# Weight loads of a hybrid decoder layer issued ahead of the first tile, through eight staging buffers

## The chip, the cores and the metric

The kernel runs on all 8 cores of one Trainium2 chip, one program per core. Time is the device time of the slowest core in microseconds; less is better. Each core has five engines, each with an instruction stream of its own that it takes strictly in order: PE (matmul), DVE (vector), ACT (activation), POOL (GpSimd) and SP (which here only issues DMAs). They meet through semaphores.

## The reference

One layer of a decoder trunk and a final RMSNorm, for a prompt of 2048 tokens and 16 short sample sequences of 8 tokens per core:

```python
h = rms_norm(x, norm_g)
q, f, i, z_a, u, v, z_b = split(h @ w_in, 7)              # 1024 -> 3584, seven groups of 512
forget = lb + (1 - lb) * sigmoid(f); logf = log(forget); k = 1 - forget
o_a, state = hgrn2_chunked(silu(q), logf, k, i, s0)       # S_t = diag(f_t) S_{t-1} + k_t v_t^T
o_a = rms_norm(o_a) * silu(z_a)
v_n = layer_norm(gelu(v))
o_b = gelu(u) * (causal W_s mixing of v_n within 128 tokens + b_s) * silu(z_b)
out = rms_norm(x + concat(o_a, o_b) @ w_out)              # 1024 -> 1024
```

Outputs are the normed rows, the recurrent states of both groups and the normed v rows of the last chunk. All arrays arrive in fp32.

## The kernel before, in words

Each core takes one prompt (16 tiles of 128 tokens) and one sample tile. The prompt is worked in "macro tiles" of two tiles (256 tokens); the order (`MT_ORDER`, L972) is macro tile 0, then the sample tile, then macro tiles 1 to 7. Per macro tile there are three kinds of work, each a Python generator that emits instructions at trace time:

- `gen_xn` (L545): loads 128 rows of x, norms them (ACT square sum, POOL power and scale), transposes them on PE and copies them to `hT` (DVE).
- `gen_proj` (L583): the projection, group by group, F, Q, ZA, ZB, U, V, I. PE multiplies into one of three rotating PSUM banks and ACT evacuates with the group's function. Between groups stands elementwise preparation of the recurrence: `kk` (DVE) and `Ln` (ACT) after F, the running sum (scan) `bb` on DVE after Q, the exponentials `E1` and `bb` (ACT) and the products `Qt`, `Kt`, `Kh` (POOL) after ZB. V has a layer norm (DVE statistics, POOL power, ACT `vhat`); I is copied to `Vt` by DVE (L751).
- `gen_Hf` and `gen_Hb` (L761, L911): the recurrence, the mixing and the output projection with `w_out`, one round behind the projection.

A loop over rounds (L1008) interleaves, one step each, the projection of round r, the recurrence of round r-1 and the norm of round r+1. What this interleaving emits first is also what each engine runs first.

The weights, 56 blocks of `w_in` and 16 of `w_out`, each 128x512 in fp32 (256 KB), are loaded once, during round 0. `load_w` (L483) issues one DMA on SP into a staging buffer and one conversion to bf16, which for `w_in` also multiplies by `norm_g`. The staging buffers are the four halves of `xres` (L480), and the conversions alternate, ACT for even blocks (L498, L496) and DVE for odd ones (L492, L490). The loads of F and Q stand ahead of the first projection (`prefetch_w(2)`, L597); each later group is emitted after the first evacuation of an earlier group (L614); `w_out` is emitted after the whole projection of round 0 (L753 to L756). A load waits for the conversion that read its buffer before, four loads back.

Order is kept by a small tracker, `Sched`: an operation names the `Buf` objects that it reads and writes. A write waits for the last write and for every reader since then; a read waits for the last write (L64 to L76). A wait stands in the engine's own stream, so that everything behind it on that engine waits too. The buffers `res` (L323) serve the constants' preparation at the start and the output rows later; between the two they are unused.

Of the kernel before, what the change touches and what calls it, by code (L numbers as in the profile page):

```python
# [10 lines left out]
AF = mybir.ActivationFunctionType  # L11
# [168 lines left out]
def build_nc():  # L180
# [39 lines left out]
    with ExitStack() as es:  # L220
# [23 lines left out]
        Bxres = [Buf("xres%d" % i) for i in range(2)]  # L244
        Bwst = [Buf("wst%d" % i) for i in range(4)]
        xn = [sb("xn%d" % i, [128, D], BF16) for i in range(1)]
# [130 lines left out]
        sem_xr = [S.dmasem("xres%d" % i) for i in range(2)]  # L377
        sem_w = [S.dmasem("wst%d" % i) for i in range(4)]
        sem_y = [S.dmasem("y%d" % i) for i in range(2)]
# [99 lines left out]

        wst = [xres[0][:, 0:512], xres[0][:, 512:1024], xres[1][:, 0:512], xres[1][:, 512:1024]]  # L480
        wcnt = [0]

        def load_w(src_ap, dst_ap, Bdst, scale_ap):  # L483
            k = wcnt[0] % 4
            wcnt[0] += 1
            S.dma("sp", sem_w[k], lambda e, sem, k=k, src_ap=src_ap: e.dma_start(out=wst[k], in_=src_ap).then_inc(sem, 16),
                  writes=[Bwst[k]])
            if wcnt[0] % 2 == 0:
                if scale_ap is None:
                    S.op("dve", lambda e, k=k: e.tensor_copy(dst_ap, wst[k]), reads=[Bwst[k]], writes=[Bdst])  # L490
                else:
                    S.op("dve", lambda e, k=k: e.tensor_scalar(dst_ap, wst[k], scale_ap, None, ALU.mult),  # L492
                         reads=[Bwst[k], Bcols], writes=[Bdst])
            else:
                if scale_ap is None:
                    S.op("act", lambda e, k=k: e.activation(dst_ap, wst[k], AF.Copy), reads=[Bwst[k]], writes=[Bdst])  # L496
                else:
                    S.op("act", lambda e, k=k: e.activation(dst_ap, wst[k], AF.Copy, scale=scale_ap),  # L498
                         reads=[Bwst[k], Bcols], writes=[Bdst])

# [82 lines left out]
        def gen_proj(m, first=False):  # L583
# [7 lines left out]

            def prefetch_w(k):
                if first:
                    for g in W_ORDER[wpos[0]:wpos[0] + k]:
                        ensure_w(g)
                    wpos[0] += k
            prefetch_w(2)  # L597

# [35 lines left out]

            for h in range(4):
                S.op("dve", lambda e, h=h: e.tensor_scalar(kkv[:, h, :], Tv[:, h, :], lncol[:, h, 2:3], lncol[:, h, 3:4], ALU.mult, ALU.add),
                     reads=fT(h) + [Bcols], writes=fkk(h))
            for h in range(4):
                S.op("act", lambda e, h=h: e.activation(Tv[:, h, :], Tv[:, h, :], AF.Ln, scale=lncol[:, h, 0:1], bias=lncol[:, h, 1:2]),  # L639
                     reads=fT(h) + fkk(h) + [Bcols], writes=fT(h))  # L640

# [3 lines left out]

            if prompt:
                S.op("dve", lambda e: e.tensor_tensor_scan(bb[:].rearrange("p h t -> p (h t)"), resetP[:], Tt[:].rearrange("p h t -> p (h t)"),  # L647
                                                          0.0, ALU.mult, ALU.add), reads=BT + [Bconst], writes=Bbb)
                bb4 = bb[:].rearrange("p h (j t) -> p h j t", j=2)
                S.op("dve", lambda e: e.tensor_copy(rcol[:], bb4[:, :, :, 63]), reads=Bbb, writes=[Brcol])  # L650
                S.op("dve", lambda e: e.tensor_scalar(nrcol[:], rcol[:], -1.0, None, ALU.mult), reads=[Brcol], writes=[Brcol])
            else:
                for h in range(4):
                    S.op("dve", lambda e, h=h: e.tensor_tensor_scan(bbv[:, h, :], resetS[:], Tv[:, h, :], 0.0, ALU.mult, ALU.add),
                         reads=BT + [Bconst], writes=Bbb)

# [7 lines left out]

            if prompt:
                S.op("act", lambda e: e.activation(ercol[mb][:], rcol[:], AF.Exp), reads=[Brcol], writes=[Bercol[mb]])
                for h in range(4):
                    for j in range(2):
                        sl = slice(128 * j, 128 * j + 128)
                        S.op("act", lambda e, h=h, j=j, sl=sl: e.activation(E1[:, h, sl], bb[:, h, sl], AF.Exp, bias=nrcol[:, h, j:j + 1]),  # L670
                             reads=[Bbb[2 * h + j], Brcol], writes=[BE1[2 * h + j]])
            else:
                S.op("act", lambda e: e.activation(E1v.rearrange("p h t -> p (h t)"), bbv.rearrange("p h t -> p (h t)"), AF.Exp),
                     reads=Bbb, writes=BE1)
            f2 = lambda a: a.rearrange("p h t -> p (h t)")
            E1g = E1v.rearrange("p h (j t) -> p h j t", t=G)
            if not prompt:
                S.op("dve", lambda e: e.tensor_copy(dcolS[:], E1g[:, :, :, G - 1:G].rearrange("p h j o -> p h (j o)")), reads=BE1, writes=[BdcolS])
            Qv, Kv, Khv = fm_view(Qt[mb], NT), fm_view(Kt[mb], NT), fm_view(Kh[mb], NT)
            S.op("pool", lambda e: e.tensor_tensor(f2(Qv), f2(qsv), f2(E1v), ALU.mult), reads=Bqs + BE1, writes=[BQt[mb]])  # L680
            if prompt:
                bbl = bb[:].rearrange("p h (j t) -> p h j t", j=2)[:, :, :, G - 1:G].rearrange("p h j o -> p h (j o)")
                S.op("act", lambda e: e.activation(dcol[mb][:], bbl, AF.Exp), reads=Bbb, writes=[Bdcol[mb]])  # L683

            if prompt:
                for h in range(4):
                    for j in range(2):
                        sl = slice(128 * j, 128 * j + 128)
                        S.op("act", lambda e, h=h, j=j, sl=sl: e.activation(bb[:, h, sl], bb[:, h, sl], AF.Exp, scale=-1.0, bias=rcol[:, h, j:j + 1]),  # L689
                             reads=[Bbb[2 * h + j], Brcol], writes=[Bbb[2 * h + j]])  # L690
            else:
                S.op("act", lambda e: e.activation(bbv.rearrange("p h t -> p (h t)"), bbv.rearrange("p h t -> p (h t)"), AF.Exp, scale=-1.0),
                     reads=Bbb, writes=Bbb)
            S.op("pool", lambda e: e.tensor_tensor(f2(Kv), f2(kkv), f2(bbv), ALU.mult), reads=Bkk + Bbb, writes=[BKt[mb]])
            S.op("pool", lambda e: e.tensor_tensor(Khv.rearrange("p h (j t) -> p h j t", t=G), Kv.rearrange("p h (j t) -> p h j t", t=G),
                                                  E1g[:, :, :, G - 1:G].to_broadcast([128, 4, NG, G]), ALU.mult),
                 reads=[BKt[mb]] + BE1, writes=[BKhat[mb]])

# [41 lines left out]
            for j, n in enumerate(tiles):  # L740
                bk = next_bank()
                vb = tidx(n) % 4

                def mmi(e, j=j, bk=bk):
                    last = None
                    for c in range(8):
                        last = e.matmul(banks[bk][:], hTm[:, c, 128 * j:128 * j + 128], w_in_sb[:, c, 512 * G_I:512 * G_I + 512],  # L747
                                        start=(c == 0), stop=(c == 7))
                    return last
                S.op("pe", mmi, reads=[BhTm[j]] + Bw_in[G_I], writes=[BK[bk]])  # L750
                S.op("dve", lambda e, bk=bk, vb=vb: e.tensor_copy(Vt[vb][:], banks[bk][:]), reads=[BK[bk]], writes=[BVt[vb]])  # L751
                yield
            if first:  # L753
                for g in W_ORDER:
                    ensure_w(g)
                ensure_w("out")  # L756

# [153 lines left out]
        def gen_Hb(n):  # L911
# [23 lines left out]
            for hf in range(2):  # L935
                bko = 7 if hf == 0 else 3

                def mm_out(e, hf=hf, bko=bko):
                    last = None
                    for c in range(8):  # L940
# [14 lines left out]
        def run(g):  # L955
            for _ in g:
                pass
# [121 lines left out]
```

## Time and profile before

| | |
|---|---|
| median of 2 runs | 707.3 us (706.41 to 708.19) |
| profiled execution | 706.48 us |
| its span, slowest core (core 5) | 703.8 us; the other cores 696.0 to 702.3 |
| granted TensorE clock, core 5 | 0.824 of full speed |
| busy share PE, PEld, DVE, ACT, POOL | 59%, 37%, 40%, 45%, 29% |
| DMA | 57.67 MB, mean 82 GB/s |

The page shows no engine above 60% busy over the whole span, so the time is set by chains of waits between engines, stage by stage. In the page's view of 40 slices, the DMA engines are most busy from about 35 to 160 us; that is the stretch in which the weights come in. From about 300 us on, the rounds repeat every 50 to 60 us.

### The profile page before, as it was taken

The page shows a single profiled execution, that of the slowest core. Times are in us where ns is not written, and L with a number is a line of the kernel's source. Part 1 is how long each engine was busy: PE and PEld are TensorE (multiplying, and loading weights), DVE is VectorE, ACT ScalarE, POOL GpSimd, SP SyncE. Part 2 cuts the span into 40 slices and gives each one's busy share as a digit, 9 for nine tenths or more (in the row PEclk, how much of TensorE's full clock was granted, in tenths as well). Part 3 has the DMA queues.
Part 4 walks back from the last instruction along what each step waited for, and adds up shares of the span by engine and source line. Part 5 has one row for each costly group of instructions (what it writes and reads, how often), then busy time and mean ns, then how long its engine had stood idle before and what let it go on. Part 6 is the DMA issues. An engine that isn't in the chain of part 4 may idle for free.

```text
span 703.8 us, 9608 instructions; the slowest of 8 cores (696.0 to 703.8 us)
## 1 busy us (share of the span) xinstructions
PE 413.4 (59%) x2832; PEld 263.8 (37%) x2832; DVE 283.7 (40%) x668; ACT 318.6 (45%) x690; POOL 201.9 (29%) x191
## 2 busy tenths in 40 slices
PE   0343535706486532477688668669759766864643
PEld 0232323306255311166356236326526623631221
DVE  0202233214664234443554356266264445536451
ACT  0012456425543722157537626735744653572231
POOL 0111001201440600022541442542444244144243
PEclk9999878765888855579989879979988988986667
DMA  4135755372033234440011012012112101001121
GB/s 123 6 119 162 227 178 180 121 214 85 0 104 92 62 104 119 110 146 31 27 65 61 31 61 91 30 61 90 31 60 68 49 7 60 31 31 46 60 75 60
DMA packets 41640, 57.67 MB, mean 82 GB/s; under 512 B 6893, under 2 KB 24949, under 8 KB 41590
## 3 DMA queue, kind: packets, MB, share of 16 engines
q1 hardware_dynamic: 41590, 57.07, 25.9%
q8 instruction: 23, 0.38, 0.2%
q14 instruction: 27, 0.22, 0.1%
HBM read 43.17 MB, written 13.89 MB: 81 GB/s over the span
## 4 chain that ended last, share of the span: by engine, by line
PE 24%; DVE 22%; ACT 20%; issue 14%; DMA 14%; SPq 2%; POOL 2%; DVEq 1%; POOLq 0%; ACTq 0%
PE bank L941 9%; DMA xres<-w_in 6%; PE bank L608 4%; PE bank L711 4%; DVE mixT L930 3%; ACT E L670 3%; ACT bb L689 3%; DVE Spb L806 2%; DVE vrs L723 2%; DVE bb L647 2%; DMA xres<-w_out 2%; ACT Tt L639 2%; ACT mixT L947 2%; ACT L700 2%; DMA xin<-xp 2%
## 5 line engine op out<-in xcount | busy, mean ns | idle before, releaser
L608 PE MATMUL bank<-hT,w_in_sb 128*128 128x256 bf16 (+1 forms) x1440 | 172.8, 282 | 43.3 <-ACT Tt L632 16.9
L608 PEld LDWEIGHTS bank<-hT,w_in_sb 128*128 128x128 bf16 x1440 | 141.7, 104 | 68.3 <-issue 45.4
L941 PE MATMUL bank<-w_out_sb,mixT 128*128 128x512 bf16 x272 | 87.3, 487 | 33.2 <-DVE t L903 26.3
L711 PE MATMUL bank<-w_in_sb,hT 128*128 128x512 bf16 x136 | 44.7, 488 | 29.3 <-ACT gu L700 27.6
L941 PEld LDWEIGHTS bank<-w_out_sb,mixT 128*128 128x128 bf16 x272 | 31.8, 120 | 79.5 <-issue 66.6
L944 DVE TENSOR_TENSOR res<-bank,xres 128x512 f32<-128x512 f32 x34 | 23.5, 692 | 77.3 <-PE bank L941 76.5
L747 PE MATMUL bank<-w_in_sb,hT 128*128 128x512 bf16 x136 | 45.2, 504 | 3.5 <-ACT gu L700 3.5
L947 ACT ACTIVATE mixT<-res 128x1024 bf16<-128x1024 f32 x17 | 17.9, 1054 | 60.7 <-DVE res L944 57.7
L951 POOL TENSOR_TENSOR res<-res,gf_bc 128x1024 f32<-128x1024 f32 x17 | 39.9, 2349 | 14.7 <-ACT res L950 14.7
L554 POOL TENSOR_SCALAR rsx<-ssx 128x1 f32<-128x1 f32 x17 | 3.5, 208 | 141.2 <-ACT xn L553 140.7
L863 DVE SCALAR_TENSOR_TENSOR s0buf<-s0buf,dcolS,bank 128x128 f32<-128x128 f32 x64 | 22.2, 347 | 50.7 <-PE bank L859 45.7
L492 DVE TENSOR_SCALAR w_in_sb<-xres,ngc 128x512 bf16<-128x512 f32 x28 | 16.2, 583 | 51.7 <-DMA xres<-w_in 51.7
L889 ACT ACTIVATE on<-bank,rso 128x128 bf16<-128x128 f32 x68 | 24.9, 367 | 26.5 <-POOL rso L543 21.7
L726 ACT ACTIVATE vhat<-gv,vrs 128x512 bf16<-128x512 f32 x17 | 13.8, 814 | 50.9 <-DVE vrs L723 40.9
L498 ACT ACTIVATE w_in_sb<-xres,ngc 128x512 bf16<-128x512 f32 x28 | 19.9, 720 | 37.6 <-DMA xres<-w_in 37.6
L680 POOL TENSOR_TENSOR Qt<-qs,E 128x1024 bf16<-128x1024 bf16 (+1 forms) x9 | 18.3, 2028 | 64.0 <-ACT dcol L683 64.0
L711 PEld LDWEIGHTS bank<-w_in_sb,hT 128*128 128x128 bf16 x136 | 15.1, 117 | 50.8 <-issue 44.4
L720 POOL TENSOR_TENSOR vrs<-vrs,mhalf 128x1 f32<-128x1 f32 x17 | 9.2, 542 | 85.6 <-DVE vrs L719 85.6
L543 POOL TENSOR_TENSOR rso<-rso,mhalf 128x4 f32<-128x4 f32 x17 | 17.4, 1022 | 56.5 <-DVE rso L542 56.5
L824 DVE SCALAR_TENSOR_TENSOR Sst<-Sst,dcol,bank 128x128 f32<-128x128 f32 x64 | 22.2, 347 | 25.2 <-PE bank L820 20.2
L812 PE MATMUL bank<-Spb,Qt 128*128 128x128 bf16 x64 | 10.2, 239 | 36.0 <-DVE Spb L806 36.0
L543 POOL TENSOR_TENSOR rsf<-rsf,mhalf 128x1 f32<-128x1 f32 x17 | 9.2, 542 | 77.1 <-DVE rsf L542 77.1
(117 smaller groups left out, 762.7 us busy)
## 6 DMA issues: line engine op xcount, KB each, us to landing
xres<-w_in SPq DMA_DIRECT2D x56, 256.0 KB, 3.7
xin<-xp SPq DMA_DIRECT2D x16, 512.0 KB, 4.1
xres<-xp SPq DMA_DIRECT2D x16, 512.0 KB, 3.8
yp<-res SPq DMA_DIRECT2D x16, 512.0 KB, 2.9
xres<-w_out SPq DMA_DIRECT2D x16, 256.0 KB, 4.0
s0buf<-s SPq DMA_DIRECT2D x16, 256.0 KB, 2.9
ss_o<-s0buf SPq DMA_DIRECT2D x16, 256.0 KB, 2.3
gf_bc<-fin_g SPq DMA_DIRECT2D x1, 512.0 KB
```

Of the source, the lines that this page charges most:

```text
L543: S.op("pool", lambda e: e.tensor_tensor(dst, dst, mhalf[:, 0:width], ALU.pow), reads=[Bdst, Bcols], writes=[Bdst])
L608: last = e.matmul(banks[bk][:, bl * NT:(bl + 1) * NT], w_in_sb[:, c, col0:col0 + 128], hTm[:, c, 0:NT], start=(c == 0), stop=(c == 7))
L670: S.op("act", lambda e, h=h, j=j, sl=sl: e.activation(E1[:, h, sl], bb[:, h, sl], AF.Exp, bias=nrcol[:, h, j:j + 1]), reads=[Bbb[2 * h + j ...
L711: last = e.matmul(banks[bk][:], hTm[:, c, 128 * j:128 * j + 128], w_in_sb[:, c, 512 * G_V:512 * G_V + 512], start=(c == 0), stop=(c == 7))
L747: last = e.matmul(banks[bk][:], hTm[:, c, 128 * j:128 * j + 128], w_in_sb[:, c, 512 * G_I:512 * G_I + 512], start=(c == 0), stop=(c == 7))
L824: S.op("dve", lambda e, h=h: e.scalar_tensor_tensor(Sst[:, hs(h)], Sst[:, hs(h)], dcol[mb][:, h, j:j + 1], banks[5][:, hs(h)], ALU.mult, A ...
L863: S.op("dve", lambda e, h=h, q=q, sbi=sbi, ubank=ubank: e.scalar_tensor_tensor(s0buf[sbi][:, hs(h)], s0buf[sbi][:, hs(h)], dcolS[:, h, q:q ...
L889: S.op("act", lambda e, h=h: e.activation(on[tb][:, hs(h)], banks[ob][:, hs(h)], AF.Copy, scale=rso[tb][:, h:h + 1]), reads=[BK[ob], Brso[ ...
L941: last = e.matmul(banks[bko][:], mixT[tb][:, c, :], w_out_sb[:, c, 512 * hf:512 * hf + 512], start=(c == 0), stop=(c == 7))
L944: S.op("dve", lambda e, hf=hf, bko=bko: e.tensor_tensor(res[tb][:, 512 * hf:512 * hf + 512], banks[bko][:], xres[tb][:, 512 * hf:512 * hf ...
L947: S.op("act", lambda e: e.activation(mixT[tb][:].rearrange("p c t -> p (c t)"), res[tb][:], AF.Square, accum_out=ssf[tb][:]), reads=[Bres[ ...
L951: S.op("pool", lambda e: e.tensor_tensor(res[tb][:], res[tb][:], gf_bc[:], ALU.mult), reads=[Bres[tb], Bconst], writes=[Bres[tb]])
```

## The change

Eight staging buffers replace four: the new four are the halves of `res[0]` and `res[1]`. The tracker gets `Bres[0]` as a second object for buffers 4 and 5, and `Bres[1]` for 6 and 7 (`Bwst_alias`): written by the load, read by the conversion. All conversions are on DVE. All 72 loads and conversions are emitted at the head of the first projection. In round 0 the preparation of the recurrence is put into functions (p1 to p4) that are emitted after the whole projection, `Vt` is copied by ACT, and the norm of the sample tile (`gX`) is emitted after the projection and no more interleaved with it. The other rounds emit what they did.

```diff
-        Bwst = [Buf("wst%d" % i) for i in range(4)]
+        Bwst = [Buf("wst%d" % i) for i in range(8)]
...
-        wst = [xres[0][:, 0:512], xres[0][:, 512:1024], xres[1][:, 0:512], xres[1][:, 512:1024]]
+        wst = [xres[0][:, 0:512], xres[0][:, 512:1024], xres[1][:, 0:512], xres[1][:, 512:1024],
+               res[0][:, 0:512], res[0][:, 512:1024], res[1][:, 0:512], res[1][:, 512:1024]]
+        Bwst_alias = {4: Bres[0], 5: Bres[0], 6: Bres[1], 7: Bres[1]}
...
         def load_w(src_ap, dst_ap, Bdst, scale_ap):
-            k = wcnt[0] % 4
+            k = wcnt[0] % 8
             wcnt[0] += 1
+            al = [Bwst_alias[k]] if k in Bwst_alias else []
             S.dma("sp", sem_w[k], lambda e, sem, k=k, src_ap=src_ap: e.dma_start(out=wst[k], in_=src_ap).then_inc(sem, 16),
-                  writes=[Bwst[k]])
-            if wcnt[0] % 2 == 0:
...
+                  writes=[Bwst[k]] + al)
+            if scale_ap is None:
+                S.op("dve", lambda e, k=k: e.tensor_copy(dst_ap, wst[k]), reads=[Bwst[k]] + al, writes=[Bdst])
             else:
...
+                S.op("dve", lambda e, k=k: e.tensor_scalar(dst_ap, wst[k], scale_ap, None, ALU.mult),
+                     reads=[Bwst[k], Bcols] + al, writes=[Bdst])
...
             def prefetch_w(k):
+                pass
+            deferred = []
+            if first:
+                for g in W_ORDER:
+                    ensure_w(g)
+                ensure_w("out")
+
+            def prep(fn):
                 if first:
-                    for g in W_ORDER[wpos[0]:wpos[0] + k]:
-                        ensure_w(g)
-                    wpos[0] += k
-            prefetch_w(2)
+                    deferred.append(fn)
+                else:
+                    fn()
...
+            def p1():
+                for h in range(4):
+                    S.op("dve", lambda e, h=h: e.tensor_scalar(kkv[:, h, :], Tv[:, h, :], lncol[:, h, 2:3], lncol[:, h, 3:4], ALU.mult, ALU.add),
+                         reads=fT(h) + [Bcols], writes=fkk(h))
+                for h in range(4):
+                    S.op("act", lambda e, h=h: e.activation(Tv[:, h, :], Tv[:, h, :], AF.Ln, scale=lncol[:, h, 0:1], bias=lncol[:, h, 1:2]),
+                         reads=fT(h) + fkk(h) + [Bcols], writes=fT(h))
+            prep(p1)
...
+            def p2():
+                if prompt:
+                    S.op("dve", lambda e: e.tensor_tensor_scan(bb[:].rearrange("p h t -> p (h t)"), resetP[:], Tt[:].rearrange("p h t -> p (h t)"),
+                                                              0.0, ALU.mult, ALU.add), reads=BT + [Bconst], writes=Bbb)
+                    bb4 = bb[:].rearrange("p h (j t) -> p h j t", j=2)
+                    S.op("dve", lambda e: e.tensor_copy(rcol[:], bb4[:, :, :, 63]), reads=Bbb, writes=[Brcol])
+                    S.op("dve", lambda e: e.tensor_scalar(nrcol[:], rcol[:], -1.0, None, ALU.mult), reads=[Brcol], writes=[Brcol])
...
+            prep(p2)
...
+            def p3():
+                if prompt:
+                    S.op("act", lambda e: e.activation(ercol[mb][:], rcol[:], AF.Exp), reads=[Brcol], writes=[Bercol[mb]])
+                    for h in range(4):
+                        for j in range(2):
+                            sl = slice(128 * j, 128 * j + 128)
+                            S.op("act", lambda e, h=h, j=j, sl=sl: e.activation(E1[:, h, sl], bb[:, h, sl], AF.Exp, bias=nrcol[:, h, j:j + 1]),
+                                 reads=[Bbb[2 * h + j], Brcol], writes=[BE1[2 * h + j]])
...
+                S.op("pool", lambda e: e.tensor_tensor(f2(Qv), f2(qsv), f2(E1v), ALU.mult), reads=Bqs + BE1, writes=[BQt[mb]])
...
+            prep(p3)
...
+            def p4():
+                if prompt:
+                    for h in range(4):
+                        for j in range(2):
+                            sl = slice(128 * j, 128 * j + 128)
+                            S.op("act", lambda e, h=h, j=j, sl=sl: e.activation(bb[:, h, sl], bb[:, h, sl], AF.Exp, scale=-1.0, bias=rcol[:, h, j:j + 1]),
+                                 reads=[Bbb[2 * h + j], Brcol], writes=[Bbb[2 * h + j]])
...
+                S.op("pool", lambda e: e.tensor_tensor(f2(Kv), f2(kkv), f2(bbv), ALU.mult), reads=Bkk + Bbb, writes=[BKt[mb]])
+                S.op("pool", lambda e: e.tensor_tensor(Khv.rearrange("p h (j t) -> p h j t", t=G), Kv.rearrange("p h (j t) -> p h j t", t=G),
+                                                      E1g[:, :, :, G - 1:G].to_broadcast([128, 4, NG, G]), ALU.mult),
+                     reads=[BKt[mb]] + BE1, writes=[BKhat[mb]])
+            prep(p4)
...
-                S.op("dve", lambda e, bk=bk, vb=vb: e.tensor_copy(Vt[vb][:], banks[bk][:]), reads=[BK[bk]], writes=[BVt[vb]])
-                yield
-            if first:
-                for g in W_ORDER:
-                    ensure_w(g)
-                ensure_w("out")
+                if first:
+                    S.op("act", lambda e, bk=bk, vb=vb: e.activation(Vt[vb][:], banks[bk][:], AF.Copy), reads=[BK[bk]], writes=[BVt[vb]])
+                else:
+                    S.op("dve", lambda e, bk=bk, vb=vb: e.tensor_copy(Vt[vb][:], banks[bk][:]), reads=[BK[bk]], writes=[BVt[vb]])
+                yield
+            for fn in deferred:
+                fn()
+                yield
...
-                     reads=[BK[bko], Bxres[tb]], writes=[Bres[tb]])
+                     reads=[BK[bko], Bxres[tb]], writes=[Bres[tb], Bwst[4 + 2 * tb], Bwst[5 + 2 * tb]])
...
-            interleave(gen_proj(m, first=(r == 0)), gH, gX)
+            if r == 0:
+                run(gen_proj(m, first=True))
+                run(gX)
+            else:
+                interleave(gen_proj(m), gH, gX)
```

The bodies of p1 to p4 are the lines that stood in their places before.

## Rows read from the trace of the kernel before

**Rows 1.** Windows of core 5: busy time by engine, granted clock, DMA share, GB/s, in each stretch.
```profile
48.00:52.00 4.00, 0.00 (x0) 0.00 (x0) 0.00 (x0) 1.15 (x2) 1.57 (x3) 1.00 0.99 384
60.00:80.00 20.00, 11.47 (x64) 8.17 (x64) 3.89 (x8) 6.09 (x9) 0.00 (x0) 0.91 0.77 232
...
157.00:165.00 8.00, 5.01 (x44) 4.54 (x44) 5.05 (x15) 4.08 (x8) 1.73 (x3) 0.50 0.65 239
```

**Rows 2.** SP queue in order of time: start, us for all, what, count.
```profile
44.17 34.67 SPq L486 DMA_DIRECT2D xres<-w_in  x24
78.99 0.33 SPq L551 DMA_DIRECT2D xin<-xs  x1
...
155.34 0.81 SPq L551 DMA_DIRECT2D xin<-xp  x2
```

**Rows 3.** Chain of waits, 44 to 160: start us, us, what was waited for or run.
```profile
60.41 4.09 DMA xres<-w_in
...
78.51 5.33 DMA xres<-w_in
```

**Rows 4.** Line 486, the weight loads: time from issue to landing.
```profile
DMA to landing us min/median/max: 2.6/3.7/6.7
```

**Rows 5.** DVE, 110 to 215: start, us for all, line, operation, count, idle before.
```profile
132.06 0.69 DVE L717 BATCH_NORM_STATS2 stat<-gv 128x6 f32<-128x512 f32 x1 [0.67 <-ACT gv L715]
...
157.21 0.43 DVE L490 CAST w_out_sb<-xres 128x512 bf16<-128x512 f32 x1 [2.43 <-DMA xres<-w_out]
```

**Rows 6.** PE, 110 to 215, in order of time.
```profile
136.98 1.06 PE L608 MATMUL bank<-hT,w_in_sb 128*128 128x128 bf16 x16
...
157.70 1.86 PE L608 MATMUL bank<-hT,w_in_sb 128*128 128x128 bf16 x16 [16.91 <-ACT Tt L632]
```

**Rows 7.** ACT, 110 to 215, in order of time.
```profile
116.08 1.28 ACT L666 ACT_TABLE_LOAD   x1
...
120.12 2.45 ACT L689 ACTIVATE bb<-bb,rcol 128x128 f32<-128x128 f32 x8
...
138.05 0.81 ACT L726 ACTIVATE vhat<-gv,vrs 128x512 bf16<-128x512 f32 x1 [2.39 <-DVE vrs L723]
...
161.63 1.06 ACT L553 ACTIVATE xn<-xin 128x1024 bf16<-128x1024 f32 x1 [3.71 <-DMA xin<-xp]
...
162.80 1.28 ACT L639 ACT_TABLE_LOAD   x1
```

**Rows 8.** DVE, up to 120, in order of time.
```profile
58.29 0.69 DVE L570 COPY hT<-bank 128x1024 bf16<-128x1024 bf16 x1 [4.05 <-PE bank L566]
58.90 0.87 DVE L492 TENSOR_SCALAR w_in_sb<-xres,ngc 128x512 bf16<-128x512 f32 x2
...
98.14 2.28 DVE L647 TENSOR_TENSOR_SCAN bb<-resetP,Tt 128x1024 f32<-128x1024 bf16 x1
...
100.81 0.17 DVE L651 TENSOR_SCALAR nrcol<-rcol 128x8 f32<-128x8 f32 x1
```

**Rows 9.** ACT, up to 120, in order of time.
```profile
37.57 0.60 ACT L476 ACTIVATE C_P<-bank 128x512 f32<-128x512 f32 x1 [9.34 <-PE bank L473]
...
86.47 1.28 ACT L639 ACT_TABLE_LOAD   x1
87.76 2.08 ACT L639 ACTIVATE Tt<-Tt,lncol 128x256 f32<-128x256 f32 x4
```

**Rows 10.** POOL, 110 to 215, in order of time.
```profile
122.72 2.13 POOL L694 TENSOR_TENSOR Kt<-kk,bb 128x1024 bf16<-128x1024 bf16 x1 [0.51 <-ACT bb L689]
125.00 1.91 POOL L695 TENSOR_TENSOR Kh<-Kt,E 128x1024 bf16<-128x1024 bf16 x1
...
162.95 0.19 POOL L554 TENSOR_SCALAR rsx<-ssx 128x1 f32<-128x1 f32 x1 [25.26 <-ACT xn L553]
...
164.01 1.12 POOL L556 TENSOR_SCALAR xn<-xin,rsx 128x1024 bf16<-128x1024 f32 x1 [0.17 <-POOL rsx L555]
```

**Rows 11.** PE, up to 120, in order of time.
```profile
91.90 1.01 PE L566 MATMUL bank<-idb,xn 128*128 128x128 bf16 x8 [3.74 <-ACT qs L643]
```

More of the change, by code:

```diff
@@ L377, in build_nc @@
         sem_xr = [S.dmasem("xres%d" % i) for i in range(2)]
-        sem_w = [S.dmasem("wst%d" % i) for i in range(4)]
+        sem_w = [S.dmasem("wst%d" % i) for i in range(8)]
         sem_y = [S.dmasem("y%d" % i) for i in range(2)]
@@ L478, in build_nc @@
         S.op("act", lambda e: e.activation(C_S[:], banks[6][:], AF.Copy), reads=[BK[6]], writes=[BW])
-        wst = [xres[0][:, 0:512], xres[0][:, 512:1024], xres[1][:, 0:512], xres[1][:, 512:1024]]
+        wst = [xres[0][:, 0:512], xres[0][:, 512:1024], xres[1][:, 0:512], xres[1][:, 512:1024],
+               res[0][:, 0:512], res[0][:, 512:1024], res[1][:, 0:512], res[1][:, 512:1024]]
+        Bwst_alias = {4: Bres[0], 5: Bres[0], 6: Bres[1], 7: Bres[1]}
         wcnt = [0]
         def load_w(src_ap, dst_ap, Bdst, scale_ap):
-            k = wcnt[0] % 4
+            k = wcnt[0] % 8
             wcnt[0] += 1
+            al = [Bwst_alias[k]] if k in Bwst_alias else []
             S.dma("sp", sem_w[k], lambda e, sem, k=k, src_ap=src_ap: e.dma_start(out=wst[k], in_=src_ap).then_inc(sem, 16),
-                  writes=[Bwst[k]])
-            if wcnt[0] % 2 == 0:
[L489 to L493, printed above, removed]
-            else:
[L495 to L499, printed above, removed]
+                  writes=[Bwst[k]] + al)
+            if scale_ap is None:
+                S.op("dve", lambda e, k=k: e.tensor_copy(dst_ap, wst[k]), reads=[Bwst[k]] + al, writes=[Bdst])
+            else:
+                S.op("dve", lambda e, k=k: e.tensor_scalar(dst_ap, wst[k], scale_ap, None, ALU.mult),
+                     reads=[Bwst[k], Bcols] + al, writes=[Bdst])
         def gen_load_w_in(groups):
@@ L633, in gen_proj @@
             yield from fm_group(G_F, ev_f)
[L635 to L640, printed above, removed]
+            def p1():
[6 more added lines that the diff above has]
+            prep(p1)
             def ev_q(bp, src, Bsrc):
@@ L644, in gen_proj @@
             yield from fm_group(G_Q, ev_q)
[L646 to L655, printed above, removed]
+            def p2():
[7 more added lines that the diff above has]
+                    for h in range(4):
+                        S.op("dve", lambda e, h=h: e.tensor_tensor_scan(bbv[:, h, :], resetS[:], Tv[:, h, :], 0.0, ALU.mult, ALU.add),
+                             reads=BT + [Bconst], writes=Bbb)
+            prep(p2)
             def ev_za(bp, src, Bsrc):
@@ L663, in gen_proj @@
             yield from fm_group(G_ZB, ev_zb)
[L665 to L674, printed above, removed]
@@ L675, in gen_proj @@
             f2 = lambda a: a.rearrange("p h t -> p (h t)")
             E1g = E1v.rearrange("p h (j t) -> p h j t", t=G)
-            if not prompt:
-                S.op("dve", lambda e: e.tensor_copy(dcolS[:], E1g[:, :, :, G - 1:G].rearrange("p h j o -> p h (j o)")), reads=BE1, writes=[BdcolS])
             Qv, Kv, Khv = fm_view(Qt[mb], NT), fm_view(Kt[mb], NT), fm_view(Kh[mb], NT)
-            S.op("pool", lambda e: e.tensor_tensor(f2(Qv), f2(qsv), f2(E1v), ALU.mult), reads=Bqs + BE1, writes=[BQt[mb]])
@@ L681, in gen_proj @@
[L681 to L697, printed above, removed]
+            def p3():
[7 more added lines that the diff above has]
+                else:
+                    S.op("act", lambda e: e.activation(E1v.rearrange("p h t -> p (h t)"), bbv.rearrange("p h t -> p (h t)"), AF.Exp),
+                         reads=Bbb, writes=BE1)
+                if not prompt:
+                    S.op("dve", lambda e: e.tensor_copy(dcolS[:], E1g[:, :, :, G - 1:G].rearrange("p h j o -> p h (j o)")), reads=BE1, writes=[BdcolS])
+                S.op("pool", lambda e: e.tensor_tensor(f2(Qv), f2(qsv), f2(E1v), ALU.mult), reads=Bqs + BE1, writes=[BQt[mb]])
+                if prompt:
+                    bbl = bb[:].rearrange("p h (j t) -> p h j t", j=2)[:, :, :, G - 1:G].rearrange("p h j o -> p h (j o)")
+                    S.op("act", lambda e: e.activation(dcol[mb][:], bbl, AF.Exp), reads=Bbb, writes=[Bdcol[mb]])
@@ new lines, in gen_proj @@
+            prep(p3)
+            def p4():
+                if prompt:
+                    for h in range(4):
+                        for j in range(2):
+                            sl = slice(128 * j, 128 * j + 128)
+                            S.op("act", lambda e, h=h, j=j, sl=sl: e.activation(bb[:, h, sl], bb[:, h, sl], AF.Exp, scale=-1.0, bias=rcol[:, h, j:j + 1]),
+                                 reads=[Bbb[2 * h + j], Brcol], writes=[Bbb[2 * h + j]])
+                else:
+                    S.op("act", lambda e: e.activation(bbv.rearrange("p h t -> p (h t)"), bbv.rearrange("p h t -> p (h t)"), AF.Exp, scale=-1.0),
+                         reads=Bbb, writes=Bbb)
+                S.op("pool", lambda e: e.tensor_tensor(f2(Kv), f2(kkv), f2(bbv), ALU.mult), reads=Bkk + Bbb, writes=[BKt[mb]])
+                S.op("pool", lambda e: e.tensor_tensor(Khv.rearrange("p h (j t) -> p h j t", t=G), Kv.rearrange("p h (j t) -> p h j t", t=G),
+                                                      E1g[:, :, :, G - 1:G].to_broadcast([128, 4, NG, G]), ALU.mult),
+                     reads=[BKt[mb]] + BE1, writes=[BKhat[mb]])
@@ L750, in gen_proj @@
                 S.op("pe", mmi, reads=[BhTm[j]] + Bw_in[G_I], writes=[BK[bk]])
-                S.op("dve", lambda e, bk=bk, vb=vb: e.tensor_copy(Vt[vb][:], banks[bk][:]), reads=[BK[bk]], writes=[BVt[vb]])
+                if first:
+                    S.op("act", lambda e, bk=bk, vb=vb: e.activation(Vt[vb][:], banks[bk][:], AF.Copy), reads=[BK[bk]], writes=[BVt[vb]])
+                else:
+                    S.op("dve", lambda e, bk=bk, vb=vb: e.tensor_copy(Vt[vb][:], banks[bk][:]), reads=[BK[bk]], writes=[BVt[vb]])
                 yield
-            if first:
-                for g in W_ORDER:
-                    ensure_w(g)
-                ensure_w("out")
+            for fn in deferred:
+                fn()
+                yield
         hcount = [0]
@@ L1011, in build_nc @@
             gH = h_round(tiles_of(MT_ORDER[r - 1])) if r >= 1 else None
-            interleave(gen_proj(m, first=(r == 0)), gH, gX)
+            if r == 0:
+                run(gen_proj(m, first=True))
+                run(gX)
+            else:
+                interleave(gen_proj(m), gH, gX)
         run(h_round(tiles_of(MT_ORDER[-1])))
```

## The prediction

> **What bounds the kernel now.** I read the busy shares first: no engine is full over the span, so the time is a sum of stages, and only the stage that the change touches matters. That is round 0. The windows show that stretch as one of waiting for DMA: while the first weights come in, from 60 to 80 us, DMA is the busiest resource at 0.77 and 232 GB/s, against 384 GB/s at 0.99 in the only moment when more than four loads stand in the queue [rows 1]. The SP queue's order of time says when weights are loaded, from 44.17 us on, with the sample's x put between them at 78.99 [rows 2]. The chain of waits shows the pace: link after link is a weight load. The links that start at 60.41 and 78.51 are the first and the last of five, so four loads take (78.51 - 60.41) / 4 = 4.5 us [rows 3]. A load lands 2.6 us after its issue at best, 3.7 in the median [rows 4]. The last conversion ends at 157.21 + 0.43 = 157.6 us [rows 5]. PE had by then stood idle for 16.9 us behind ACT [rows 6], because ACT's stream had the `w_out` conversions in front of the sample tile's evacuations. But the first tile's whole preparation was done by then: its exponentials ran at 116 to 123 us, beside the loads, so that ACT was at the sample's `Ln` by 162.80, 5.2 us after the last weight, 3.7 of which it waited for an x load [rows 7]. What counts is how those two numbers change: when the weights end (call it D), and how much work stands between D and that `Ln`. Behind it the rounds emit what they did.
>
> **The loads.** The eight buffers are not eight for the tracker. Load 5 writes `Bres[0]`, which conversion 4 has just been made a reader of; so load 5 waits until load 4 has landed and been converted. Load 7 waits for conversion 6 likewise. SP takes its stream in order, so everything behind waits too. Per eight loads that leaves two batches: 5 and 6, then 7, 0, 1, 2, 3, 4.
>
> First stall: loads 0 to 4 go out at once, but DVE gets to them only behind the second `hT` copy. Two conversions from 58.90 on take 0.87 us, 0.38 a step and 0.49 for the last [rows 8], so five end at 58.90 + 4 x 0.38 + 0.49 = 60.9, and load 5 goes out at 61.0. (Before, ACT took the first ones sooner.)
>
> A round has no row, so I bound it. Floor: first landing at 2.6 [rows 4], each further one 256 KB / 384 GB/s = 0.68 later [rows 1], a conversion and hand-over 0.6 [rows 8]. The pair: 2.6 + 0.68 + 0.6 = 3.9. The six: 2.6 + 5 x 0.68 + 0.6 = 6.6; their issue, 0.48 apart [rows 2], is not the limit. Round: 10.5. Ceiling: the median landing, 3.7, for each batch's first: 12.7. Four loads in flight before would by the floor's arithmetic have taken 2.6 + 0.7 + 0.1 = 3.4 and took 4.5, 1.1 more for 1 MB, which points to the ceiling; but the new demand, 2 MB in 12 us, is under the 232 GB/s of before, which points away from it. I take 11.8 (4.5 + 7.3).
>
> F's weights are then complete at 61.0 + 4.5 + 3.1 + 0.6 = 69.2, and each further group, `w_out` included, one round later: D = 69.2 + 8 x 11.8 = 163.6. With the floor D = 68.1 + 84.0 = 152.1, with the ceiling 70.3 + 101.6 = 171.9. Against 157.6 that is **+6.0** (-5.5 to +14.3).
>
> The Trainium skill (SBUF — State Buffer, "The DMA setup-cost knee") prices a transfer at 2 us plus its bytes over 436 GB/s, 2.6 us for 256 KB. That is the shortest landing of this trace, not its median of 3.7 [rows 4]; with the page's price alone, an estimate, a round would be 10.0 us, D 148 and the time 727 us.
>
> DVE takes over ACT's 36 conversions: 72 x 0.49 = 35 us of work in a stretch of 100 us in which it has nothing else. ACT's relief buys nothing, since PE waits for weights there. Both cost zero as long as the loads are slower than 0.5 us each.
>
> **What now stands behind D.** DVE's stream has all 72 conversions ahead of the first V statistics. ACT's `vhat` waits for those, and behind it stand the second V evacuation, the `Vt` copies, p1 to p4 and the sample's norm. So from D on, in series:
> - V's statistics, power and `vhat` for two tiles: from 132.06 to 138.05 + 0.81, 6.8 [rows 5, 7].
> - Two `Vt` copies on ACT: like the copy of a bank at 37.57, 0.60 each, 1.2 [rows 9]. `kk` runs beside them on DVE.
> - p1, table load and four `Ln`: 86.47 to 89.84, 3.4 [rows 9].
> - p2, scan and two columns: 98.14 to 100.98, 2.8 [rows 8].
> - p3 and p4 on ACT: 116.08 to 120.12 + 2.45, 6.5 [rows 7].
> - `Kt` and `Kh` on POOL, until 126.91: 4.3 [rows 10]. The sample's norm stands behind them on POOL; its square on ACT runs beside them.
> - The sample's power and scale on POOL: 162.95 to 165.13, 2.2 [rows 10].
> - Its transposes 1.0 [rows 11] and `hT` copy 0.7 [rows 8], with two hand-overs 1.9.
> - F of the sample in two halves on PE, with tile 0's scores and `Kh` transposes between, as in the emitted order. Half a group took 1.06 at 136.98 and 1.86 at 157.70, after the idle stretch [rows 6], in a window with a granted clock of 0.50, the 1.2 GHz level [rows 1]. PE will have idled as long here, so 1.9 each; 0.8 for what is between (sixteen small matmuls; eight transposes are 1.0 [rows 11]) and 0.5 for the evacuation: 5.1. At full clock it would be 1.6 less.
> - The next tile's square on ACT, 1.2 [rows 7]. Its x has long landed, so the wait of 3.7 is gone.
>
> Sum 35.4, against 5.2: **+30.2**. Moved without cost: the sample's x is issued behind the 72 loads, some 3 us before D, and needed 21 us after D; a landing of 6.7, the worst of the weights [rows 4], fits three times. The `xres` loads and the next x follow it at once. The new `Bwst` writes in the output add wait for conversions of DVE itself, done long before: zero.
>
> Sum: 706.5 (profiled execution; the median, 707.3, is 0.1% above) + 6.0 + 30.2 = **743 us**, 5% slower. From the bounds on D: 731 to 751; with some 3 us for the chain behind D, **728 to 754**.
>
> **Rivals.**
> A. The loads do run ahead, eight deep, as the words of the change say. It decides at one point, whether load 5 is issued before conversion 4 has ended. Then 67 loads go at 0.68: D = 61.0 + 2.6 + 66 x 0.68 + 0.6 = 109, and the end of the chain comes 109 + 35.4 - 162.8 = 18.4 us earlier: 688. For it speaks the 0.99 share in the moment with six transfers queued [rows 1]; against it, that the tracker's rule (a write waits for all readers) has no exception for a half of a tile. 4%. The Trainium skill (DMA: Bandwidth & Descriptors, "Rules for kernel authors") says to issue a DMA early and wait for it late; by that rule this rival is what happens. No row shows five weight loads in flight.
> B. Within 2%: rounds of 9.2 us or less (D up to 142), or 20 us of the delay absorbed in later rounds. Rounds under 10.5 contradict [rows 1, 4], and I saw no later wait for something with a clock of its own: the rounds' DMAs are issued by the chain itself. 4%.
> C. All eight cores pull the same blocks at once and every batch's first landing is near the worst, 6.7 [rows 4]: a round of 18.7 (8.0 + 10.7), D = 226 and 805 us; half way there, 774. Against it: before, they also loaded at once, at more GB/s. 5%.
>
> **Numbers.** The forecast has 87%, its range all but the edges of it. About 2% can be told from no change here. Faster by more than that: 0.04 (A); within: 0.05 (B and the edge); slower: 0.91.
>
> **What will show it.** In the profile after: the weight loads issued in twos and sixes, with SP waiting for DVE and not for ACT; 10.5 to 12.7 us between groups; last conversion at 152 to 172; first V statistics directly behind it; PE with no work for some 30 us from there; `Kh` of tile 0 ending 25 us after the last conversion; the sample's `Ln` table load 35 us after it; then the same picture as before, shifted. It is wrong if more than six loads are in flight at once, if statistics run ahead of the last conversion, or if the delay at the sample's `Ln` is not that of the end.

## The result and the profile after

The changed kernel takes 740.8 us in the median (738.8 to 743.5), beside 705.7 for the kernel before on the same chip: a ratio of 1.049, 95% interval 1.047 to 1.051. The forecast was 743 (728 to 754). The profiled execution took 742.8 us, 740.1 of it the span of core 5. Against the span before, 703.8, that is +36.3 us.

First the SP queue of core 5 in the changed kernel: who ended its waits between 44 and 175 us, with total us, times, longest.

```profile
SPq L111 <- DVE w_in_sb L494: 57.6, 14, 6.9
SPq L111 <- DVE w_out_sb L492: 19.1, 4, 5.8
SPq L111 <- DMA res<-w_in: 8.4, 2, 5.9
```

14 + 4 = 18 waits for DVE: nine rounds with two stops each. The chain of waits of the same kernel shows the two batches of a round (start, us, what):

```profile
61.45 2.99 DMA res<-w_in
64.53 0.50 DVE w_in_sb L494
...
67.40 4.67 DMA res<-w_in
72.16 0.50 DVE w_in_sb L494
...
154.63 4.86 DMA res<-w_out
...
164.67 2.96 DMA res<-w_out
```

Links are now loads into `res` alone, the halves that share a `Buf`: 61.45 is load 6, after which load 7 may go; 67.40 is load 12, after which load 13 may go. The first stop ended where it was forecast: load 5 went out at 61.07. Over the stretch of the weights the window answers to the second row of [rows 1], 232 GB/s at 0.77 (stretch, length, PE, PEld, DVE, ACT, POOL, granted clock, DMA share, GB/s):

```profile
61.00:97.00 36.00, 13.63 (x78) 9.92 (x79) 11.43 (x24) 2.39 (x4) 0.00 (x0) 0.86 0.54 176
```

Eight buffers moved the weights more slowly than four. What then stands behind the last conversion answers to [rows 5 to 11], DVE, ACT, POOL and PE in turn, each in order of time:

```profile
167.72 0.43 DVE L492 CAST w_out_sb<-res 128x512 bf16<-128x512 f32 x1 [3.19 <-DMA res<-w_out]
168.18 0.69 DVE L728 BATCH_NORM_STATS2 stat<-gv 128x6 f32<-128x512 f32 x1
...
179.46 2.29 DVE L653 TENSOR_TENSOR_SCAN bb<-resetP,Tt 128x1024 f32<-128x1024 bf16 x1 [4.09 <-ACT Tt L643]
...
195.67 0.69 DVE L566 COPY hT<-bank 128x1024 bf16<-128x1024 bf16 x1 [13.37 <-PE bank L562]
```

```profile
174.18 0.82 ACT L737 ACTIVATE vhat<-gv,vrs 128x512 bf16<-128x512 f32 x1 [2.39 <-DVE vrs L734]
174.90 1.06 ACT L763 ACTIVATE Vt<-bank 128x512 bf16<-128x512 f32 x2
175.98 1.28 ACT L643 ACT_TABLE_LOAD   x1
...
185.15 2.46 ACT L699 ACTIVATE bb<-bb,rcol 128x128 f32<-128x128 f32 x8
...
198.67 1.28 ACT L635 ACT_TABLE_LOAD   x1 [10.02 <-PE bank L611]
...
203.19 1.28 ACT L643 ACT_TABLE_LOAD   x1 [0.93 <-DVE kk L640]
```

```profile
187.75 2.13 POOL L704 TENSOR_TENSOR Kt<-kk,bb 128x1024 bf16<-128x1024 bf16 x1 [0.52 <-ACT bb L699]
190.03 1.91 POOL L705 TENSOR_TENSOR Kh<-Kt,E 128x1024 bf16<-128x1024 bf16 x1
```

```profile
141.97 5.18 PE L758 MATMUL bank<-w_in_sb,hT 128*128 128x512 bf16 x16 [6.29 <-DVE w_in_sb L494]
194.56 1.01 PE L562 MATMUL bank<-idb,xn 128*128 128x128 bf16 x8 [47.41 <-POOL xn L552]
196.72 1.86 PE L611 MATMUL bank<-hT,w_in_sb 128*128 128x128 bf16 x16 [1.16 <-DVE hT L566]
```

The last weight is converted at 168.15. The first V statistics follow within 0.03 us: they had been ready to run since the V projection, and stood behind the conversions in DVE's stream. From there to the sample tile's `Ln` table load at 203.19 the links follow one another, with no engine busy for long, and PE idle for 47.4 us.

### The profile page after: what moved, and what is told of

The parts are those of the page before. It is cut to its first block, busy times and chain, and to the rows that moved or that the text cites. A ratio compares the mean times of both kernels' runs of the same rounds, so it can differ in the third digit from the quotient of the medians.

```text
span 740.1 us, 9547 instructions; the slowest of 8 cores (729.8 to 740.1 us)
## 1 busy us (share of the span) xinstructions
PE 409.9 (55%) x2832; PEld 262.6 (35%) x2832; DVE 296.6 (40%) x702; ACT 295.0 (40%) x655; POOL 201.7 (27%) x191
## 4 chain that ended last, share of the span: by engine, by line
PE 23%; DVE 22%; ACT 17%; DMA 16%; issue 13%; SPq 4%; POOL 3%; DVEq 1%; POOLq 0%; ACTq 0%
PE bank L954 8%; DMA res<-w_in 7%; PE bank L611 5%; PE bank L722 3%; DMA res<-w_out 3%; DVE mixT L943 3%; ACT bb L699 2%; SPq L489 2%; ACT E L681 2%; DVE bb L653 2%; DVE Spb L819 2%; DVE vrs L734 2%; DMA s0buf<-s 2%; ACT Tt L643 2%; DMA ss_o<-s0buf 2%
## 5 line engine op out<-in xcount | busy, mean ns | idle before, releaser
L954 PE MATMUL bank<-w_out_sb,mixT 128*128 128x512 bf16 x272 | 85.8, 479 | 33.2 <-DVE t L916 26.3
L722 PE MATMUL bank<-w_in_sb,hT 128*128 128x512 bf16 x136 | 48.0, 519 | 27.2 <-ACT gu L711 20.8
L562 PE MATMUL bank<-idb,xn 128*128 128x128 bf16 x136 | 12.4, 245 | 68.5 <-POOL xn L552 59.8
L758 PE MATMUL bank<-w_in_sb,hT 128*128 128x512 bf16 x136 | 39.6, 454 | 6.3 <-DVE w_in_sb L494 6.3
L960 ACT ACTIVATE mixT<-res 128x1024 bf16<-128x1024 f32 x17 | 17.9, 1054 | 59.1 <-DVE res L957 57.2
L562 PEld LDWEIGHTS bank<-idb,xn 128*128 128x128 bf16 x136 | 10.0, 110 | 72.3 <-issue 71.7
L494 DVE TENSOR_SCALAR w_in_sb<-res,ngc 128x512 bf16<-128x512 f32 x28 | 13.6, 486 | 47.4 <-DMA res<-w_in 46.7
L864 PE MATMUL bank<-Qt,s0b 128*128 128x8 bf16 x64 | 3.9, 167 | 48.4 <-ACT s0b L857 48.3
```

Of the source, the lines that this page charges most:

```text
L562: last = e.transpose(pbank[:, 128 * c:128 * c + 128], xn[xb][:, 128 * c:128 * c + 128], idb[:])
L954: last = e.matmul(banks[bko][:], mixT[tb][:, c, :], w_out_sb[:, c, 512 * hf:512 * hf + 512], start=(c == 0), stop=(c == 7))
```

## The experiments

Two theories stood against each other. Mine: two losses, the loads held back by the shared `Buf` (pairs), and some 35 us of work that DVE's stream puts behind the last conversion. The rivals: eight cores pulling the same blocks set the pace whatever the waits; or the deferral, or the move of conversions to DVE, costs in itself. Two numbers of each profile decide: the end of the last conversion (D) and the sample's `Ln` table load, each on the slowest core. The ratios in the last column are each to the kernel before on the same chip.

| kernel | D, us | `Ln`, us | `Ln` behind D | time over before, 95% interval |
|---|---|---|---|---|
| before | 157.6 | 162.8 | 5.2 | 1 |
| changed | 168.2 | 203.2 | 35.0 | 1.049 (1.047 to 1.051) |
| free halves | 118.6 | 153.6 | 35.0 | 0.977 (0.973 to 0.982) |
| `w_out` behind p1 to p4 | 182.0 | 196.1 | 14.1 | 1.037 (1.034 to 1.041) |
| four buffers | 141.6 | 177.4 | 35.7 | 1.008 (1.004 to 1.011) |
| staging alone | 179.2 | 184.0 | 4.8 | 1.025 (1.022 to 1.027) |
| before, eight free | 131.8 | 135.8 | 4.0 | 0.961 (0.957 to 0.964) |
| free, `w_out` last | 146.4 | 149.7 | 3.3 | 0.976 (0.972 to 0.980) |
| no deferral | 166.4 | 204.0 | 37.6 | 1.055 (1.051 to 1.060) |
| before, eight free, all on DVE | 130.3 | 133.7 | 3.3 | 0.951 (0.948 to 0.954) |

**Free halves.** The changed kernel, each half tracked for itself.

```diff
-            al = [Bwst_alias[k]] if k in Bwst_alias else []
+            al = []
+            first_use = [Bwst_alias[k]] if wcnt[0] in (5, 7) else []
...
-                  writes=[Bwst[k]] + al)
+                  writes=[Bwst[k]] + first_use)
```

> The changed kernel, with one edit: only the first use of a half of res waits for Bres (loads 4 and 6), later loads and the conversions name the half's own Bwst alone, so that load 5 no longer waits for conversion 4. Theory (the pairs set the pace of the loads, and what stands behind the last conversion is a fixed 35 us): 67 loads at 0.68 us from 61 us on, last conversion at 109 to 118 instead of 168, the sample's Ln 35 us behind it, and the whole time 50 to 59 us less than the changed kernel's 740.8: 682 to 691. Rival (eight cores pulling the same blocks set the pace, whatever the waits): rounds of eight stay near 12 us, last conversion near 165, time near 740.

Measured: 691.5 us, ratio 0.977, D at 118.6 and `Ln` 35.0 behind it, as in the changed kernel. The pairs alone cost 50 us of loading, and the rival of a pace set by eight cores falls. The window of the weights, core 6 of that kernel, and the time from issue to landing of its weight loads:

```profile
61.00:97.00 36.00, 21.47 (x160) 16.79 (x160) 19.88 (x42) 7.14 (x11) 0.00 (x0) 0.95 0.98 308
```

```profile
DMA to landing us min/median/max: 4.1/6.4/8.1
```

The DMA engines are full (a share of 0.98) at 308 GB/s: 256 KB in 0.85 us, more than the 0.68 of [rows 1], which was one moment of 4 us. Hence D and the time came some 0.5 us past the late ends of what was expected.

**`w_out` behind p1 to p4.** Pairs kept.

```diff
-                ensure_w("out")
...
             for fn in deferred:
                 fn()
                 yield
+            if first:
+                ensure_w("out")
```

> The changed kernel, with the 16 loads and conversions of w_out emitted behind p1 to p4 instead of ahead of the projection; the pairs stay. Theory: the V statistics now stand behind 56 conversions, at 141.6 us by the trace of the changed kernel, and the sample's Ln follows 35 us later, at 177 instead of 203; the w_out loads run beside the preparation. Time 740.8 - 26 = 715, 710 to 722. Rival (the 35 us behind the last conversion are not a chain of their own but follow the end of the loading, whatever is loaded): Ln stays 35 us behind the last of 72 conversions and the time within 5 us of 740.

Measured: 736.7 us, beside 709.1 for the kernel before on its chip; a gain of 7 us on the changed kernel in `Ln`, not 26. The time lies within the rival's 5 us of 740, but `Ln` is 14.1 behind D and not the rival's 35: neither came out. The statistics did move ahead, to 143.2, and tile 0's `Kh` was done at 166.9. But two things stood in queues that I had not walked through. SP's queue in order of time, and ACT's stream:

```profile
141.20 24.35 SPq L489 DMA_DIRECT2D res<-w_out  x4
165.64 1.81 SPq L489 DMA_DIRECT2D xres<-w_out  x4
167.54 10.95 SPq L489 DMA_DIRECT2D res<-w_out  x4
178.70 0.33 SPq L547 DMA_DIRECT2D xin<-xs  x1
```

```profile
182.94 1.06 ACT L549 ACTIVATE xn<-xin 128x1024 bf16<-128x1024 f32 x1 [20.41 <-DMA xin<-xs]
```

Four issues take 24.35 us: load 61 waits 17.9 us of it for conversion 60, which now stood behind the scan on DVE. And the sample's x waits behind all of `w_out` on SP. The work left the place behind D and a wait took its place.

**Four buffers.** The changed kernel with the staging of before.

```diff
-            k = wcnt[0] % 8
+            k = wcnt[0] % 4
```

> The changed kernel with the four staging buffers of before: all 72 loads up front, all conversions on DVE, the preparation deferred. Theory: without the pairs, four loads take between 3.2 us (2.6 to land, 0.6 to convert and hand over) and the 4.5 of the kernel before; with 4.0, 17 cycles from 59.4 on end at 131, so last conversion 118 to 139, Ln 35 behind it, and a time of 740.8 - (168 - 131) = 704, 691 to 712. So half the buffers would be faster than eight. Rival (the pace is one of bytes over eight cores, 1.5 us per load): last conversion near 168 and 740. Second rival (DVE alone with all conversions is what costs): also no better than 735.

Measured: 715.9 us beside 709.1, ratio 1.008, D at 141.6; 26.5 us less of loading than with eight aliased buffers. Half the buffers are faster, as the theory says. D and the time missed their ranges, D by 2.6 us, and the miss is in the size of the cycle of four loads. In the chain of waits it runs from 61.62 to 134.20, 16 cycles, 4.5 us each, as before [rows 3], not 4.0:

```profile
61.62 3.71 DMA xres<-w_in
...
134.20 6.92 DMA xres<-w_out
```

**Staging alone.** The kernel before with the eight aliased buffers (the change's `wst`, `Bwst_alias`, `% 8` and `al`, put into both branches of `load_w`).

```diff
-            k = wcnt[0] % 4
+            k = wcnt[0] % 8
             wcnt[0] += 1
+            al = [Bwst_alias[k]] if k in Bwst_alias else []
```

> The kernel before with the eight aliased buffers alone: loads emitted by group as before, conversions alternating between ACT and DVE, preparation in its old places. Theory: the pairs slow the loads by the same 1.4 to 1.5 us each or a little more, since conversions on ACT wait behind its other work; last conversion 165 to 175 instead of 157.6; but the preparation stays beside the loads, so the sample's Ln stands 5 us behind it, not 35. Time 705.7 + 8 to 17 = 714 to 723. Rival (the pairs cost nothing, the whole loss is the deferral): 704 to 708. Second rival (ACT's waits and the pairs multiply): over 730.

Measured: 727.0 us beside 709.1, ratio 1.025: D at 179.2 and the time, each 4 us over what was expected, and `Ln` 4.8 behind D. The pairs cost 21 us at `Ln` here, and D came 11 us later than in the changed kernel. Conversions 4 and 6 are now ACT's, and 25.8 us of SP's waits between 44 and 180 us ended with a conversion on ACT; that these stood behind ACT's evacuations is the likely cause, and no run takes it alone.

**No deferral.** The changed kernel with p1 to p4 run in their old places.

```diff
-                    deferred.append(fn)
+                    fn()
...
-            if r == 0:
-                run(gen_proj(m, first=True))
-                run(gX)
-            else:
-                interleave(gen_proj(m), gH, gX)
+            interleave(gen_proj(m, first=(r == 0)), gH, gX)
```

> The changed kernel with p1 to p4 back in their places and the sample's norm interleaved again; loads and conversions as changed, pairs included. Theory (the preparation falls behind the last conversion because DVE's stream has 72 conversions ahead of kk, whether or not it is deferred): kk starts at 168 as the statistics did, ACT's Ln behind it holds the evacuations of Q and all that follows, and the projection itself is now behind the loads too; the sample's Ln 30 to 45 us behind the last conversion, time 735 to 752. Rival (the deferral itself is the loss): preparation back beside the loads, Ln 5 to 10 us behind the last conversion, time 710 to 720.

Measured: 744.1 us, ratio 1.055, `Ln` 37.6 behind D. The deferral is not the loss. DVE shows it in order of time: `kk`, whose input had been there for over 90 us, directly behind the last conversion.

```profile
165.99 0.43 DVE L492 CAST w_out_sb<-res 128x512 bf16<-128x512 f32 x1 [3.36 <-DMA res<-w_out]
166.45 1.38 DVE L640 TENSOR_SCALAR kk<-Tt,lncol 128x256 bf16<-128x256 f32 x4
```

A second queue held the same work here. ACT's stream had the sample's square ahead of p1's `Ln`, and the sample's x is issued on SP behind all 72 loads:

```profile
167.91 1.06 ACT L549 ACTIVATE xn<-xin 128x1024 bf16<-128x1024 f32 x1 [94.86 <-DMA xin<-xs]
```

Either of the two would have kept `Ln` behind D, so this run does not tell them apart. In the changed kernel it is DVE's stream alone: the statistics follow the conversion emitted ahead of them at once, and the sample's x is needed some 20 us later.

**Before, eight free.** Staging alone, with the free halves of the first run.

> The kernel before (loads by group, conversions on ACT and DVE in turn, preparation in its old places) with eight staging buffers of which each is tracked for itself: only the first use of a half of res (loads 4 and 6) waits for Bres. Theory (pairs and the work behind the last conversion are the two losses, so that without either the deeper staging is a gain): loads at the 0.83 us each of the run with free halves, with gaps where ACT or DVE waits; last conversion 115 to 135 instead of 157.6, the sample's Ln 5 to 9 us behind it; time 25 to 40 us under the kernel before. Rival (ACT's conversions, which stand behind its evacuations, hold the loads as before, whatever the depth): last conversion above 150, time within 8 us of the kernel before.

Measured: 678.0 us beside 705.9, ratio 0.961, D 131.8, `Ln` 4.0 behind it. Both losses are gone, and eight buffers are a gain of 4%. A second run, beside the last kernel below, with its expectation:

> The kernel before with eight buffers tracked one by one, conversions in turn on ACT and DVE, once more beside the run above on the same chip: 0.957 to 0.964 of the kernel before.

It gave 0.961 (0.956 to 0.966).

**Free, `w_out` last.** The free halves, with `ensure_w("out")` moved behind `run(gX)`.

> The changed kernel with free halves (as in the first run of the series) and the 16 w_out loads emitted behind the sample's norm, so that the sample's x is issued ahead of them and DVE reaches its hT copy first. Theory: V statistics at 104 us, behind 56 conversions; the hT copy 28.5 us later at 132; then the w_out conversions, until 143, and the sample's Ln close behind, at 145 instead of 154.5; 8 to 11 us less than the kernel with free halves. This also tests the reading of the run with w_out behind p1 to p4, which gained 4 us instead of 26: there ACT waited 20.4 us for the sample's x, which SP issued behind w_out. Rival (that run failed for another reason, the w_out loads as such being on the path): no gain over the kernel with free halves.

Measured: 689.3 us, ratio 0.976: no gain over the free halves that can be told. The `hT` copy came at 131.64, as expected, D at 146.4, 3 us later than expected, and `Ln` at 149.7, 4 us earlier than with the free halves instead of 9:

```profile
148.53 1.06 ACT L550 ACTIVATE xn<-xin 128x1024 bf16<-128x1024 f32 x1 [10.63 <-DMA xin<-xp]
```

ACT waited 10.6 us for the next tile's x, issued behind `w_out` on SP: the same queue as in the run with `w_out` behind p1 to p4, one tile on. So the reading of that run holds, and the remedy was not one.

**Before, eight free, all on DVE.** In `load_w`, `if wcnt[0] % 2 == 0` becomes `if True`.

> The kernel before with eight buffers tracked one by one (the fastest so far, 0.9605 of the kernel before) and, as in the change, every conversion on DVE; loads by group and preparation in their old places. Theory (conversions on DVE cost nothing in themselves; it is their place ahead of everything in its stream that cost): the loads no longer stop while ACT runs Ln and the exponentials (in the run before, gaps of 6 to 8 us in the issue of loads at 77, 101 and 114 us), the last conversion comes 5 to 12 us earlier than its 125 to 132, and the time is 3 to 12 us less than that kernel's. Rival (DVE is now what holds the loads, behind kk, the scan and the statistics, all of which wait for ACT): no gain, or up to 10 us more.

Measured: 673.6 us, ratio 0.951; the kernel with conversions in turn, on the same chip, 680.6 and 0.961. This is the fastest of all. DMA share over 61 to 130 us is 0.85 on its slowest core, at 263 GB/s:

```profile
61.00:130.00 69.00, 37.27 (x276) 25.79 (x276) 43.17 (x89) 22.45 (x44) 9.53 (x8) 0.85 0.85 263
```

With ACT and DVE in turn, beside it on the same chip, it was 0.78 and 250 GB/s on its own slowest core:

```profile
61.00:130.00 69.00, 36.72 (x251) 24.52 (x249) 24.17 (x50) 41.68 (x74) 9.19 (x8) 0.82 0.78 250
```

D on these two cores is the same, 130.3 and 130.2, but the first of them began its weight loads 3.7 us later. In the median of the eight cores D came 3.5 us earlier (128.7 to 125.2; I had expected 5 to 12), `Ln` 4.2 and the end 4.4. So the gain is shown, and most of it stands at D. That it comes from ACT's gaps, as I had argued, is shown in part: on these two cores SP's waits between 44 and 130 us that ended with a conversion went from 32.1 us on ACT and 6.9 on DVE to 35.5 on DVE.

## Why the prediction was right, point by point

**The two batches per round: right.** SP waited for DVE twice per eight loads, and the run with free halves, which takes these waits alone away, brought D from 168.2 to 118.6.

**Their size: too small.** The first stop (forecast 61.0) and F's weights (69.2) came as worked out. The pair took 4.4 us in the mean of nine, against 4.5. The six took 8.0 in the mean of eight, against 7.3, and over the ceiling of 7.7: I had let loads follow one another at 0.68 us, the spacing of one good moment [rows 1], while in nearly each six one landing came 1.1 to 2.1 us after the last. A round was 12.4, not 11.8, and D 168.2, not 163.6: 4.6 us more. This is the term of the sum that was mis-sized.

The Trainium skill (HBM Reference, "Specifications (TRN2)") gives each core about 358 GB/s when both cores of a pair stream; 256 KB would take 0.73 us by it, an estimate. With all eight streaming and the DMA engines full, the trace of the free halves shows 308 GB/s (305 to 314 over its eight cores), 0.85 us; the measurement decides.

**What stands behind D: right, 35.0 against 35.4**, and 35.0 and 35.7 in two further kernels with D at other times. Link by link: V's statistics to `vhat` 6.8 (6.8), `Vt` 1.1 (1.2), p1 3.4 (3.4), p2 2.8 (2.8), p3 and p4 5.2 (6.5: no table load stood between `Ln` and `Exp`; it came at 198.67, ahead of the sample's `Tanh`, where I had none, so that the sum stays by luck), POOL 4.3 and 2.2 (4.3 and 2.2). The run without deferral shows that it is not the deferral. That it is the place of the conversions ahead of everything in DVE's stream is shown by where the statistics start: within 0.1 us of the conversion emitted ahead of them, the 72nd at 168.2 here, and the 56th in the two runs that move `w_out`, at 143.2 and 104.1. And the last run shows that conversions on DVE are no loss where they are emitted group by group.

**The shift to the end: 4 us of it went.** At `Ln` the delay was 40.4 us (forecast 36.2), at the end 36.3. This is a step that failed, and the prediction had named it as a sign of being wrong: I had said that the rounds after it only shift. They emit the same instructions in the same order on PE, ACT and POOL, and on DVE too, but took less time. Tiles 3 to 13 of the order (from the third to the thirteenth square of `res` on ACT) took 287.4 to 287.7 us on all eight cores before, and 281.7 to 284.4 after. The profile puts it into PE's busy time, here five rounds of each kernel, before and then after:

```profile
338.00:625.00 287.00, 213.68 (x1512) 134.90 (x1510) 138.19 (x313) 159.68 (x366) 112.81 (x99) 0.89 0.15 52
```

```profile
378.20:662.60 284.40, 210.06 (x1514) 134.99 (x1511) 137.71 (x314) 160.42 (x368) 112.39 (x98) 0.88 0.15 53
```

PE is busy 3.6 us less for the same matmuls, and in the median of its cores every kernel of this study had shorter rounds than the kernel before (282.2 to 285.7 us, against 287.5). The mean granted clock is not higher, but it counts PE's idle time too. One of these ten tiles, from the fifth square to the sixth, before and then after, shows what changes:

```profile
395.86:420.62 24.76, 16.04 (x77) 7.28 (x75) 14.54 (x36) 8.50 (x24) 9.48 (x9) 0.79 0.12 43
```

```profile
435.75:458.89 23.14, 13.29 (x78) 6.72 (x76) 14.47 (x36) 8.62 (x23) 9.47 (x9) 0.85 0.13 46
```

By the clock's records in the two traces (core 5, the same ten tiles), 58.6 us of PE's busy time lay at the lower of its two levels (1.2 GHz) before and 52.8 after, while PE's idle time at that level grew from 6.2 to 15.5 us. Half a group takes 1.06 us at one level and 1.86 at the other [rows 6]; by that, an estimate, the 5.8 us are worth 2.5 of the 3.6. Over the eight cores of all eleven profiles, the rounds are shorter where less of PE's work lies at the lower level (correlation 0.92). So most of it goes with where the low stretches of the clock fall; why they fall on less of PE's work when the start is moved stays open, and there is one profile of each kernel.

So the closeness of 743 to 740.8 is luck: 4.6 us too little at D was made up by 0.4 too much in the chain behind it and by 4.1 us that the later rounds gave back. Without the last of these the time would still have lain within 728 to 754.

**The rivals.** That the loads run ahead (A) was ruled out by the tracker, as said; without the shared `Buf` it gave 691 where A had 688. The moment at 48 us, which spoke for A, was not the only one with more than four loads queued: from 80.7 to 83.2 us there were five, with the sample's x, at a share of 0.95 and 311 GB/s over 80 to 84. The Trainium skill (DMA: Bandwidth & Descriptors, "Rules for kernel authors"), to issue early and wait late, holds in the runs with free halves; in the changed kernel the wait stood in the issuing stream itself. Rounds of 9.2 us (B) and batches near the worst landing (C) did not come.

## What to carry to other kernels

A staging buffer is only as deep as the objects that the dependency tracker gives it: two halves under one name are one buffer, with a full load and a conversion between them, and eight of these were slower than four real ones. Work that is put at the head of an in-order stream is ahead of everything emitted later, ready or not, so before moving loads or conversions up, walk through each engine's stream and the issuing queue and ask what now stands behind them. Here the same eight buffers and the same conversions on one engine are worth 5% when the halves are tracked one by one and the loads stay group by group.

## What the runs showed of the hardware that was not expected

With six to eight loads in flight on each of eight cores, the DMA engines were 0.98 busy at 308 GB/s (305 to 314 per core), while a 4 us stretch with the x loads reached 384 at 0.99 [rows 1]; a load's landing rose from 3.7 us in the median [rows 4] to 6.4, and throughput was still a third higher than with four in flight. And the same instructions in the same order took 1 to 2% less in the later rounds when their start had been moved, with less of PE's work at the lower level of its clock (52.8 us against 58.6 on core 5).
